# The order of the V matmul and the next token group's row product in a gather loop

**Profile.** How to read it: one execution, slowest core, us unless ns; L and a number is a source line. 1 busy time by engine, 2 the same in 40 slices (tenths; PEclk the granted TensorE clock), 3 DMA queues, 4 the chain that set the end, 5 groups by cost and what they waited for, 6 DMA issues and landing times.

```text
span 1727.4 us, 24494 instructions
## 1 busy us (share of the span) xinstructions
PE 1223.4 (71%) x8581; PEld 473.6 (27%) x8581; DVE 1152.8 (67%) x2895; ACT 593.2 (34%) x1597; POOL 702.9 (41%) x534
## 2 busy tenths in 40 slices
PE   2985799767777775767778857587777565676565
PEld 2453346521222441112224411132244111111010
DVE  6479834828556799685567996945679954555454
ACT  3011111014653333437433334365333333333232
POOL 0036400025444433553554435624544365555552
PEclk8997889888689997877899978769899788868876
DMA  9654280179999999999999999989999999999997
GB/s 339 225 209 159 88 305 14 60 261 391 418 367 422 421 401 397 400 421 403 364 422 421 391 396 413 421 352 351 422 421 392 382 414 421 421 422 421 421 421 315
DMA packets 109361, 608.88 MB, mean 352 GB/s; under 512 B 11432, under 2 KB 15736, under 8 KB 43192
## 3 DMA queue, kind: packets, MB, share of 16 engines
q0 software_dynamic: 73728, 536.90, 76.3%
q1 hardware_dynamic: 31752, 61.77, 9.9%
q10 hardware_dynamic: 3760, 8.65, 1.3%
HBM read 600.60 MB, written 6.55 MB: 351 GB/s over the span
## 4 chain that ended last, share of the span: by engine, by line
DMA 35%; PE 27%; DVE 22%; issue 8%; ACT 6%; POOL 1%; SPq 0%; DVEq 0%; ACTq 0%; POOLq 0%
DMA ring<-in_peer_uv,eidT 33%; PE acc L822 6%; PE H L806 6%; PE A L607 5%; DVE ring L1385 5%; DVE wq_sb L1100 3%; PE B L747 2%; PE acc L779 1%; POOL ring L543 1%; DVE prT L1296 1%; ACT L1021 1%; ACT lhs L1030 1%; ACT L933 1%; ACT gel L1021 1%; PE A L669 1%
## 5 line engine op out<-in xcount | busy, mean ns | idle before, releaser
L543 POOL DMA_INDIRECT ring<-in_peer_uv,eidT x512 | 638.0, 1246 | 860.1 <-PE acc L822 668.7
L1385 DVE SCALAR_TENSOR_TENSOR ring<-ring,hrow 128x1024 f32<-128x1024 f32 x512 | 617.3, 1222 | 340.2 <-DMA ring<-in_peer_uv,eidT 236.7
L822 PE MATMUL acc<-ring,lhs 128*32 128x256 f32 x4096 | 387.6, 461 | 393.5 <-ACT lhs L1030 388.1
L806 PE MATMUL H<-front,cst 32*32 32x512 f32 x2048 | 348.6, 758 | 6.8 <-ACT hrow L1013 2.4
L822 PEld LDWEIGHTS acc<-ring,lhs 128*32 128x32 f32 x4096 | 88.9, 118 | 805.8 <-ACT lhs L1030 724.5
L1021 ACT ACTIVATE gel<-dots 128x1 f32<-128x1 f32 x512 | 102.6, 200 | 564.5 <-DVE ring L1385 561.9
L1013 ACT ACTIVATE hrow<-H 128x512 f32<-128x512 f32 x256 | 151.6, 592 | 184.5 <-PE H L806 182.1
L1030 ACT ACTIVATE lhs<-gmask,gel 128x4 f32<-128x4 f32 x512 | 154.1, 301 | 18.9 <-DVE gmask L1360 1.4
L747 PE MATMUL B<-tile_in,wq_sb 128*128 128x128 f32 x1024 | 134.9, 290 | 8.3 <-DMA wq_sb<-in_peer_wq 8.3
L747 PEld LDWEIGHTS B<-tile_in,wq_sb 128*128 128x128 f32 x1024 | 126.3, 202 | 26.0 <-issue 17.5
L806 PEld LDWEIGHTS H<-front,cst 32*32 32x32 f32 x2048 | 43.4, 115 | 143.2 <-issue 69.7
(11 more groups left out here) (192 smaller groups left out, 1139.2 us busy)
## 6 DMA issues: line engine op xcount, KB each, us to landing
wq_sb<-in_ada_w SPq DMA_DIRECT2D x8, 2048.0 KB, 10.9
wq_sb<-in_peer_wq SPq DMA_DIRECT2D x4, 2048.0 KB, 11.5
ring<-in_peer_uv,eidT POOLq DMA_INDIRECT x512, 13.7
ring<-in_ada_w SPq DMA_DIRECT2D x2, 2048.0 KB, 13.1
front<-in_ada_w SPq DMA_DIRECT2D x2, 2048.0 KB, 14.1
ring<-in_w_in SPq DMA_DIRECT2D x2, 2048.0 KB, 8.1
front<-in_w_in SPq DMA_DIRECT2D x2, 2048.0 KB, 9.5
shared<-in_sub_t ACTq DMA_DIRECT2D x4, 1024.0 KB, 9.3
```

The source lines that it names most:

```text
L543: pool.indirect_dma_start(uvbuf[t % NB], None, peer_uv[0], bass.IndirectOffsetOnAxis(ap=eidT[:, j % 2, at:at + 1], axis=0),).then_inc(uv_l ...
L806: last = mm(H[rows, :], ident[rows, at:at + 1].broadcast_to([32, 32]), front[rows, 1 + j % 2, half * 512:(half + 1) * 512], start=True, st ...
L822: last = mm(acc[k % 2][32 * c4:32 * c4 + 32, 0:256], lhs[:, g % 2, n % 8, :], vbuf[s % NB][:, 256 * c4:256 * c4 + 256], start=(s % 32 == 0 ...
L1385: v.scalar_tensor_tensor(out=buf, in0=buf, scalar=1.0, in1=hrow[:, n % 2, :], op0=ALU.mult, op1=ALU.mult, accum_out=dots[:, s % DB:s % DB ...
```

**Starting point.**

- median of 3 runs: 1739.21 us (1735.67 to 1741.64)
- profiled execution: 1729.16 us, span 1727.4 us
- mean granted TensorE clock: 0.838
- PE busy: 1223.4 us (71%)
- VectorE busy: 1152.8 us (67%)
- ScalarE busy: 593.2 us (34%)
- GpSimd busy: 702.9 us (41%)
- expert gathers (software queue): 536.90 MB, 76.3% of 16 engines' span

**Task.**

```python
def peer_ffn(h, wq, sub_keys, u_tab, v_tab):
    ...
        top_s, pos = lax.top_k(cand, PEER_TOPK)
        eid = jnp.take_along_axis(cand_id, pos, axis=-1)
        g = jax.nn.softmax(top_s, axis=-1)
        ug = u_tab[eid]
        a = jax.nn.gelu(jnp.einsum('td,thkd->thk', xb, ug).astype(jnp.float32), approximate=False)
        vg = v_tab[eid]
        return jnp.einsum('thk,thkd->td', (g * a).astype(xb.dtype), vg)
```

**Change tried.** In each step of PE's gather loop the row product for the next token group, issued in the first two slots of a group, stands behind the slot's V matmul and no longer ahead of it. The waits of both stay as they are, and no other engine's program changes.

```diff
             for s in range(NT * SLOTS):
                 n, g = divmod(s, 4)
                 k = s // 32
-                if g < 2 and n + 1 < 32 * NT:
-                    make_row(n + 1, g)
                 if s % 32 == 0 and k >= 2:
                     pe.wait_ge(fin_ready, k - 1)
                 pe.wait_ge(lhs_ready, s + 1)
@@
                     last = mm(acc[k % 2][32 * c4:32 * c4 + 32, 0:256], lhs[:, g % 2, n % 8, :],
                               vbuf[s % NB][:, 256 * c4:256 * c4 + 256], start=(s % 32 == 0), stop=(s % 32 == 31))
                 last.then_inc(v_used, 1)
+                if g < 2 and n + 1 < 32 * NT:
+                    make_row(n + 1, g)
                 if s % 32 == 31:
                     j, R = divmod(k, 4)
                     pe.wait_ge(x2_ready, j + 1)
```

**Effect.** Change in run time: +4.9%.

The kernel with the new order takes 1822.58 us (1818.48 to 1827.08, 4 runs), against 1737.53 us for the kernel before in the same comparison: the ratio is 1.0487, 95% interval [1.0454, 1.0519], so 85 us slower. The profiled execution has a span of 1821.2 us, 93.8 us more than before.

What follows compares the result with a forecast made beforehand. The prediction took transfers at 421 GB/s, about 2.49 us per slot, to bound the gather loop. Losses of 9 + 5 + 5 + 6 us minus 8 us gave 17 us: 1756 us, range 1738 to 1776 us.

Steps and rivals of the forecast that it cites:

- main mechanism: Gather loop: ScalarE waits for V and the row before copying hrow, so its next gelu starts late, 1.7 us in two of four slots.
- Hidden where the transfers set the pace: Gather loop: ScalarE's longer chain costs no time where transfers set the pace and up to seven buffers are in flight.
- 7.3 us of loop for four slots: Gather loop, new order: one group of four slots takes about 7.3 us by ScalarE's loop, against 9.96 us of transfers.
- The row ready when lhs is written: Kernel before, gather loop: the row was ready when ScalarE had written lhs, so the hrow copy followed at once.
- The attention term: Attention stretches: 14 us at most per stretch, counted as 9 us in the third tile, 5 in each of the first two.
- 8 slots with a row at 1.7 us: One attention stretch: of about 17 slots, 8 carry a row and each adds 1.7 us, 14 us at most.
- The top-16 term: Top-16 stretches: VectorE may wait for hrow, adding 2 us per tile, 6 us in the sum.
- V released a row sooner: Where PE is late: V no longer runs after the row product, which gives 8 us back.
- The rival by which the kernel would become faster: Attention stretches: PE is late, buffers freed one row earlier outweigh later copies; 1728 us, chance of faster 0.07.

**Why the prediction was wrong.**

The kernel became 85 us slower, not 17 us as forecast (1756 us, up to 1776 us in the range). The direction and the main mechanism, a ScalarE that copies hrow only behind V and the row, were right. The size was not: the losses in the attention and top-16 stretches were put far too low, two smaller ones had no term, and a gain was counted that did not come.

**Main cause.** The row product puts the hidden rows that VectorE multiplies with into a bank, and ScalarE copies them from there into hrow; V is the matmul that uses ScalarE's lhs column. With the row product behind V, in two of four slots ScalarE, which works in program order, stands at the copy of hrow until V and the row product are done, and only then starts the gelu and the lhs of the next slot, which release the next V, the next tile's pieces and the next buffer. ScalarE's wait for the row product rose from 182 to 617 us. With PE's new order kept and ScalarE's copy moved one slot later, that wait fell back to 186 us and the kernel took 1755.8 us, against 1822.6 us with the change and 1737 us before: four fifths of the loss hang on this one coupling. From the other side, with PE's old order and ScalarE made to wait for V alone, the kernel took 1761.6 us.

**Hidden where the transfers set the pace: right.** The prediction had 7.3 us of loop for four slots, a figure whose terms it does not list, against 9.96 us of transfers. In 100 us of the last tile with the change, about ten groups of four slots, ScalarE was busy for 29.0 us and stood for 50.7 us at the copy: some 8 us for four slots. The tile, which has no pieces behind its slots, took 319.6 us before and 319.1 us after, at 417 GB/s both times.

**The row ready when lhs is written: nearly so only there.** The prediction took it that the copy followed at once in the kernel before. In the first 100 us of the last tile ScalarE waited 7 us for the row, but over the whole loop 182 us, 31 us of it in the three attention stretches.

**The attention term, 19 us for three tiles: this step failed.** The prediction bounded it by 8 slots with a row at 1.7 us, 14 us per tile, and then cut it to 5, 5 and 9 us because the transfers seemed to lose only some 6 us in the first tiles. The stretches lost 44 us (183.1 to 227.4 us). With the new order in these 18 slots of each tile alone the kernel took 1779.1 us, 43 us more than before. Two things were misread. The bytes per second of a window (394 GB/s from 430 to 520 us, 380 GB/s in the first tile's attention slots themselves) do not tell whether its slots wait for them, as the transfers also fill up buffers. The 18 attention slots took 57.6, 60.2 and 65.3 us in the three tiles, against 44.8 us of transfers (18 x 2.49 us), and VectorE waited only 2.0 to 2.7 us of them for gathers:

```profile
DVE lg L1237 <- PE A L669: 16.1, 7, 4.4
...
DVE ring L1385 <- DMA ring<-in_peer_uv,eidT: 2.7, 3, 1.3
```

This is the first tile, in the kernel before. None of these stretches was held by transfers, so there was no reason for a discount. And the number of row slots is 10, not 8: 30 in all. ScalarE's wait for the row rose from 31 to 81 us in them, 1.7 us for each as the prediction had it, though that is partly luck: each copy now waits 2.7 us, with V and the row often at the lower clock, and 1.0 us was waited before. Of this, 44 / 30 = 1.5 us came through to the time. VectorE waited 94 us instead of 54 us for the logits, which stand behind V on PE.

**The top-16 term, 2 us per tile: this step failed too.** The 49 slots of each tile behind which the query projection and the top-16 searches run lost 31 us in three tiles (405.1 to 435.9 us). VectorE is the busiest engine there (116.5 of 135.1 us in the third tile), so a wait for hrow has little idle time to hide in. In the change's trace one wait in such a stretch reads as follows (timeline of VectorE: start, us, operation, idle before and releaser):

```profile
1080.70 1.23 DVE L1385 SCALAR_TENSOR_TENSOR ring<-ring,hrow 128x1024 f32<-128x1024 f32 x1 [3.60 <-ACT hrow L1013]
```

Over the loop that wait grew from 33 to 122 us. The prediction named it but gave it 6 us. In the top-16 stretches themselves the wait and the time go together:

```
                                   VectorE waits for hrow   the stretches take
kernel before                            3.4 us                 405.1 us
old order, copy one slot later          14.0 us                 417.3 us
new order, copy one slot later          26.9 us                 431.2 us
new order (the change)                  38.8 us                 435.9 us
```

This points to hrow reaching VectorE later, by the later copy as well as by the later row product. It is argued and not shown, as each line is one execution and no run changed this wait alone. With the new order and the later copy the 26 us lost here are more than the 18 us by which that kernel is slower; with the old order and the later copy the 12 us lost here are made up by attention stretches that are 9 us shorter, and the kernel took 1739.3 us, no measurable loss.

**The indexer pieces and the output projection, no term in the sum.** The first eight slots of a tile's work lost 14 us in three tiles, and the 21 slots behind the attention lost 6 us. The prediction left them out. The 20 slots between the first eight and the attention gave 6 us back: they took 145.4 us before and 139.8 us after, both less than the 149 us of their transfers (60 x 2.49 us), so they live on buffers that were filled before them.

**V released a row sooner, 8 us back: did not come.** GpSimd's wait for V, which frees a buffer, grew from 669 to 789 us. V had indeed been held in the kernel before: at 167 of 256 copies ScalarE had written lhs and still had to wait for the row, 182 us in all, and V stood behind that same row. But letting V go first did not pay: with the new order and ScalarE's copy one slot later, V goes first without ScalarE's stand, and the kernel was still 18.5 us slower than before. The rival by which the kernel would become faster rested on the row product's 13.5% of the chain in the attention stretch; that share was time in which PE worked, but moving the row behind V did not take it off the chain. Over the third tile's attention slots its share rose from 13.3% to 18.5%, and in the whole chain from 6% to 12%.

**The clock.** The prediction used the high-clock durations of V and row (0.64 and 1.06 us) for its 1.7 us. ScalarE's mean wait for the row became 617.4 / 246 = 2.5 us. In the third tile's attention stretch the granted clock fell from 0.81 to 0.73. It was 0.72 with the new order and the copy moved a slot later, and that stretch took 67.8 us instead of 78.0 us, so the lower clock alone is not the cause of its loss. V and the row took 1.08 and 1.93 us at the lower level against 0.64 and 1.06 us at the higher one, so it lengthens ScalarE's stand.

**What to carry to other kernels.**

An operation can be nearly free where it fills an engine's idle time ahead of a wait, as the row product did in the last tile; behind the wait it was in the latency of everyone who needed its result. Before moving it, look at the consumer's program order: if another engine's very next instruction is to fetch that result, all that it does afterwards moves too. Then try to move the fetch as well: here that won back four fifths of the loss, but not all. To judge whether such latency is hidden, take the time of the very slots concerned against the time of their transfers, and see for what their engines wait, rather than the bytes per second of a window; where those slots are already longer than their transfers, count the added latency in full, as a first estimate.

**What the runs showed that was not expected.**

The row product of a group comes in two halves, in its first two slots. With only the first half behind V the kernel lost 53 us, with only the second 28 us, together 81 of the 85 us. The attention stretches lost alike in both (29 and 28 us); the first half lost more in the first eight slots of a tile and in the top-16 stretches. With the first half moved PE waits 204.4 us for ScalarE's copy ahead of the next row product and V, with the second half 3.3 us, and in the kernel before 67.3 us; whether that is the reason was not tried.

Each change between gelu and the attention's function on ScalarE costs a table load of 1.28 us (74 loads in the whole kernel, 95 us). In the third tile's attention stretch there are 16, and the chain holds 11.8% + 11.8% of 65.4 us, 15.4 us, of such loads before the change, so ScalarE had little room there for another wait. The Trainium skill (ScalarE: Activation LUTs, "What ACT_TABLE_LOAD costs") gives about 1283 ns for the load, and the trace agrees: the mean of the loads is 1283 ns, here those ahead of the gelu.

```profile
L1021 ACT ACT_TABLE_LOAD x37 | 47.5, 1283 | 0.7
```
